# The opening and norm stages as one program, with 1 MB weight pieces and row products in four column groups

## The edit

The opening stage and pre_stage become one program. Each group of 512 columns now arrives as four pieces of 1 MB (four of the 16 rows of each partition) in a ring of five, and the groups are taken in the order 4, 0, 5, 1, 6, 2, 7, 3, so that a group of scale columns is followed by the shift columns of the same features. All eight are row products on TensorE. The stationary operand is now 32 columns wide (two vectors, the rest zero), and the four matmuls of a piece write to four groups of 32 rows of one PSUM bank, which are added when the row is turned: a matmul with a 0/1 matrix of two columns in place of the transpose. ScalarE copies the rows out in place of VectorE. After each pair of groups four feature blocks are normalised, scaled, shifted and split, and their gate matmuls stand behind the next groups' products. All blocks now take one form (gain with the norm on VectorE, shift with the split). Token, square and row buffers lie over memory that is written later by the split values. The deleted pre_stage is shown only in part.

```diff
-def opening_stage(nc, a, consts, cols, mod, vec, x_all, x_inv, c_act):
...
+def opening_stage(nc, a, consts, cols, vec, x, x_inv, c_act, c_pad, u, tok, rows, sq, sum_sq, w_small, w_parts, h_dram, raw):
     GROUP = 4
     WIDE = GROUP * P
     TILES = TOK // P
-    RING = 3
-    KINDS = ["rows", "sums", "rows", "rows", "sums", "rows", "rows", "rows"]
+    RING, ROWS_IN = 5, 4
+    PIECES = KD // ROWS_IN
+    GROUPS = [4, 0, 5, 1, 6, 2, 7, 3]
...
+    x_ctx, x_lat = x
+    regions = [(0, CTX, vec["gain_c"], vec["shift_c"]), (CTX, LAT, vec["gain_l"], vec["shift_l"])]
...
-        w = [sb(f"w{i}", KD, WIDE) for i in range(RING)]
...
+        w = [sb(f"w{i}", ROWS_IN, WIDE) for i in range(RING)]
+        eps = sb("eps", 1)
...
-        acc = [ctx.enter_context(nc.psum_tensor(f"mod_acc{i}", [2, WIDE], F32)) for i in range(2)]
-        mod_p = ctx.enter_context(nc.psum_tensor("mod_p", [P, MB, 2], F32))
+        acc = [ctx.enter_context(nc.psum_tensor(f"mod_acc{i}", [P, WIDE], F32)) for i in range(2)]
+        mod_p = ctx.enter_context(nc.psum_tensor("mod_p", [P, 2 * KD, 2], F32))
...
             sp.dma_start(c_in[:, 0, :], a["c"].rearrange("b (p k) -> (b p) k", k=KD)).then_inc(c_loaded, 16)
             sp.dma_start(c_in[:, 1, :], a["c_ctx"].rearrange("(p k) -> p k", k=KD)).then_inc(c_loaded, 16)
-            for n in range(len(KINDS)):
-                if n >= RING:
-                    used(sp, n - RING)
-                sp.dma_start(w[n % RING][:], w_v[:, :, n * WIDE:(n + 1) * WIDE]).then_inc(w_in[n % RING], 16)
+            for m, g in enumerate(GROUPS):
+                for j in range(PIECES):
+                    n = m * PIECES + j
+                    if n >= RING:
+                        sp.wait_ge(piece_done, n - RING + 1)
+                    sp.dma_start(w[n % RING][:], w_v[:, j * ROWS_IN:(j + 1) * ROWS_IN, g * WIDE:(g + 1) * WIDE]).then_inc(w_in[n % RING], 16)
+                if m == 1:
+                    at = 0
+                    for part in w_parts:
+                        n = part.shape[1]
+                        sp.dma_start(w_small[:, :, at:at + n], part.rearrange("(k p) n -> p k n", p=P)).then_inc(small_in, 16)
+                        at += n
+            sp.wait_ge(copied, 4 * TILES)
+            sp.dma_start(h_dram.rearrange("b p t -> p b t"), x_lat[:]).then_inc(kept, 16)
+            sp.wait_ge(kept, 16)
...
-            def product(n):
-                m = count("rows", n)
-                pe.wait_ge(w_in[n % RING], 16 * (n // RING + 1))
+            def product(m):
+                if m == 0:
+                    pe.wait_ge(c_set, 1)
                 if m >= 2:
                     pe.wait_ge(row_set, m - 1)
-                for k in range(KD):
-                    last = pe.matmul(acc[m % 2][:, :], c_act[:, k, :], w[n % RING][:, k, :], start=(k == 0), stop=(k == KD - 1))
-                last.then_inc(row_ready, 1)
-            def row_out(n):
-                m = count("rows", n)
+                for j in range(PIECES):
+                    n = m * PIECES + j
+                    pe.wait_ge(w_in[n % RING], 16 * (n // RING + 1))
+                    for kk in range(ROWS_IN):
+                        last = pe.matmul(acc[m % 2][kk * B32:(kk + 1) * B32, :], c_pad[:, j * ROWS_IN + kk, :], w[n % RING][:, kk, :],
+                                         start=(j == 0), stop=(j == PIECES - 1))
+                    last.then_inc(piece_done, 1)
+            def row_out(m):
                 pe.wait_ge(row_set, m + 1)
+                if m == 0:
+                    pe.wait_ge(sel_set, 3)
+                if m == 1:
+                    pe.wait_ge(cols_set, len(ROWS))
+                if m >= 2:
+                    pe.wait_ge(vec_set, m - 1)
                 for b in range(GROUP):
-                    last = pe.transpose(mod_p[:, n * GROUP + b, :], mod_row[:, m % 2, b * P:(b + 1) * P], ident[0:2, 0:2])
+                    last = pe.matmul(turned_rows[m % 2][:, b, :], mod_row[:, b * P:(b + 1) * P], sel[:], start=True, stop=True)
                 last.then_inc(row_turned, 1)
-            def col_out(n):
-                m = count("sums", n)
-                pe.wait_ge(others_in, 16 * (len(consts) - 1))
-                pe.wait_ge(col_sum, 2 * KD * (m + 1))
-                for b in range(GROUP):
-                    for t in range(2):
-                        last = pe.matmul(mod_p[:, n * GROUP + b, t:t + 1], col_acc[:, t, b * P:(b + 1) * P], ones[:, 0:1],
-                                         start=True, stop=True)
-                last.then_inc(col_ready, 1)
+            def gates(ks):
+                for k in ks:
+                    pe.wait_ge(lo_set, k + 1)
+                    for r, (t0_, n, _, _) in enumerate(regions):
+                        out, (hi, lo) = gate_sums[r][0:GATES, 0:n], u[r]
+                        pe.matmul(out, small_hi[:, k, :], hi[:, k, :], start=(k == 0), stop=False)
+                        pe.matmul(out, small_hi[:, k, :], lo[:, k, :], start=False, stop=False)
+                        last = pe.matmul(out, small_lo[:, k, :], hi[:, k, :], start=False, stop=(k == KD - 1))
+                return last
             for i in range(TILES - 2):
                 turn(i)
-            pe.wait_ge(c_set, 1)
-            for n in range(len(KINDS)):
-                if KINDS[n] != "rows":
-                    continue
-                m = count("rows", n)
-                product(n)
-                if m > 0:
-                    row_out(max(i for i in range(n) if KINDS[i] == "rows"))
-                if m < 2:
-                    turn(TILES - 2 + m)
-                if m == 2:
-                    col_out(1)
-                if m == 3:
-                    pe.wait_ge(rows_in, 16 * n_rows)
-                    for t in range(len(ROWS)):
-                        if t >= 4:
-                            pe.wait_ge(cols_set, 4)
-                        pe.transpose(cols_p[:, t % 4, :], rows[:, t, :], ident[:]).then_inc(cols_ready, 1)
-                if m == 4:
-                    pe.wait_ge(others_in, 16 * (len(consts) - 1))
-                    pe.wait_ge(added, TILES)
-                    pe.matmul(wide[0][:].rearrange("p k t -> p (k t)"), ones[:], sum_sq[:, 0:512], start=True, stop=True)
-                    pe.matmul(wide[1][:].rearrange("p k t -> p (k t)")[:, 0:TOK - 512], ones[:], sum_sq[:, 512:TOK], start=True, stop=True
-                              ).then_inc(sums_ready, 1)
-                    col_out(4)
-            row_out(len(KINDS) - 1)
+            product(0)
+            turn(TILES - 2)
+            row_out(0)
+            turn(TILES - 1)
+            pe.wait_ge(rows_in, 16 * n_rows)
+            for t in range(len(ROWS)):
+                if t >= 4:
+                    pe.wait_ge(cols_set, 4)
+                pe.transpose(cols_p[:, t % 4, :], rows[:, t, :], ident[:]).then_inc(cols_ready, 1)
+            product(1)
+            row_out(1)
+            pe.wait_ge(others_in, 16 * (len(consts) - 1))
+            pe.wait_ge(added, TILES)
+            pe.matmul(wide[0][:].rearrange("p k t -> p (k t)"), ones[:], sum_sq[:, 0:512], start=True, stop=True)
+            pe.matmul(wide[1][:].rearrange("p k t -> p (k t)")[:, 0:TOK - 512], ones[:], sum_sq[:, 512:TOK], start=True, stop=True
+                      ).then_inc(sums_ready, 1)
+            product(2)
+            row_out(2)
+            product(3)
+            row_out(3)
+            pe.wait_ge(small_lo_set, 1)
+            for m in range(4, len(GROUPS)):
+                product(m)
+                row_out(m)
+                if m % 2 == 0:
+                    gates(range(4 * (m // 2 - 2), 4 * (m // 2 - 1)))
+            gates(range(4 * (len(GROUPS) // 2 - 2), KD)).then_inc(gates_ready, 1)
+            pe.wait_ge(rows_set, len(regions))
+            for m in range(CHUNKS):
+                last = pe.transpose(gates_turned[:, m * GATES:(m + 1) * GATES], gate_rows[0:GATES, m * P:(m + 1) * P], ident[0:GATES, 0:GATES])
+            last.then_inc(rows_turned, 1)
...
+            def row(m):
+                act.wait_ge(piece_done, PIECES * (m + 1))
+                if m >= 1:
+                    act.wait_ge(row_turned, m)
+                act.activation(mod_row[:], acc[m % 2][:, :], ACT.Copy).then_inc(row_set, 1)
+            def high(ks):
+                for k in ks:
+                    act.wait_ge(vec_set, 2 * (k // GROUP) + 2)
+                    act.wait_ge(normed, k + 1)
+                    for (at, n, _, shift), (hi, _) in zip(regions, u):
+                        ins = act.activation(hi[:, k, :], ring[:, k % SLOTS, at:at + n], ACT.Identity, bias=shift[:, k:k + 1])
+                    ins.then_inc(hi_set, 1)
             for i in range(TILES):
                 if i >= 2:
...
                     act.wait_ge(c_loaded, 32)
-                    act.activation(c_act[:].rearrange("p k w -> p w k"), c_in[:], ACT.Silu).then_inc(c_set, 1)
+                    act.wait_ge(cleared, 1)
```

(213 more changed lines are left out.)

116 lines of the change are left out of this document (10 added, 106 removed).

## The program it belongs to

```python
def rms_norm(x, w):
    y = xf * lax.rsqrt(jnp.mean(xf * xf, axis=-1, keepdims=True) + EPS)
    return (y * w.astype(jnp.float32)).astype(x.dtype)
...
    c_act = jax.nn.silu(c)
    cc_act = jax.nn.silu(c_ctx)
        mod_lat = c_act @ w_ada[l] + b_ada[l]
        mod_ctx = cc_act @ w_ada[l] + b_ada[l]
...
    shift_l, scale_l, gate_l = jnp.split(mod_lat, 3, axis=-1)
    shift_c, scale_c, gate_c = jnp.split(mod_ctx, 3, axis=-1)
    u_l = rms_norm(h_lat, pre_w) * (1 + scale_l[:, None]) + shift_l[:, None]
    u_c = rms_norm(h_ctx, pre_w) * (1 + scale_c) + shift_c
    z_l, xbc_l, dt_l, qkv_l, b_l, a_l = _split_proj(u_l @ w_in)
    z_c, xbc_c, dt_c, qkv_c, b_c, a_c = _split_proj(u_c @ w_in)
```

## Where the time went without the edit

| what | us |
| --- | --- |
| median of 3 runs | 4014.65 (4012.24 to 4020.4) |
| span of the profiled execution | 4017.9 |
| TensorE busy, of the span | 3635.5 (90%) |
| VectorE busy, of the span | 1998.8 (50%) |
| ScalarE busy, of the span | 1513.7 (38%) |
| DMA over the span | 109 GB/s |

### Profiler output for the unedited kernel

One profiled execution on the slowest core, in us unless ns is written; L12 is line 12 of the kernel. 1 busy time (PEld: TensorE's weight loads), 2 busy tenths in 40 slices (PEclk: granted clock), 3 DMA queues, 4 the chain that ended last, 5 costly groups with the idle time before them and its releaser, 6 DMA issues. The chain is left out here.

```text
span 4017.9 us, 50439 instructions
## 1 busy us (share of the span) xinstructions
PE 3635.5 (90%) x20182; PEld 2995.2 (75%) x20182; DVE 1998.8 (50%) x3101; ACT 1513.7 (38%) x2512; POOL 430.6 (11%) x334
## 2 busy tenths in 40 slices
PE   6699999899647679999999879999999899989998
PEld 2288888787546558778888768787899788867786
DVE  6554555464567533555555553445533344444454
ACT  1322222244545343455655642323222344432332
POOL 1000000042221000011101140020000000013011
PEclk8899999899878889999999989999999999999999
DMA  9344343223232253233322253335755667633332
GB/s 353 123 159 130 103 134 108 87 54 104 97 100 83 64 160 102 89 111 90 94 84 82 61 160 97 92 97 90 121 118 116 103 107 105 108 87 115 92 91 88
DMA packets 585417, 437.91 MB, mean 109 GB/s; under 512 B 63734, under 2 KB 519874, under 8 KB 583904
## 3 DMA queue, kind: packets, MB, share of 16 engines
q1 hardware_dynamic: 578272, 414.88, 39.4%
q10 hardware_dynamic: 6048, 19.14, 1.2%
q0 software_dynamic: 864, 0.67, 0.1%
HBM read 381.31 MB, written 53.26 MB: 108 GB/s over the span
## 5 line engine op out<-in xcount | busy, mean ns | idle before, releaser
L1913 DVE TENSOR_TENSOR w_lo<-w,w_hi 128x512 fp32r<-128x512 f32 x446 | 303.7, 697 | 598.3 <-ACT w_hi L1906 598.3
L1906 ACT ACTIVATE w_hi<-w 128x512 fp32r<-128x512 f32 x446 | 272.8, 626 | 586.0 <-PE od_acc L1892 177.5
L3670 PE MATMUL ta_acc<-ta_x_hi,w_hi 128*128 128x512 f32 x1024 | 404.5, 395 | 13.6 <-DVE ta_x_lo L3810 8.2
L3780 DVE TENSOR_TENSOR w_lo<-w,w_hi 128x512 fp32r<-128x512 f32 x260 | 207.4, 800 | 407.2 <-ACT w_hi L3698 405.5
L3671 PE MATMUL ta_acc<-ta_x_lo,w_hi 128*128 128x512 f32 x1024 | 401.8, 392 | 0.0
L3672 PE MATMUL ta_acc<-ta_x_hi,w_lo 128*128 128x512 f32 x1024 | 401.4, 392 | 0.0
L3698 ACT ACTIVATE w_hi<-w 128x512 fp32r<-128x512 f32 x260 | 164.1, 631 | 507.0 <-PE ta_acc L3672 474.9
L1890 PE MATMUL od_acc<-od_u_hi,w_hi 128*128 128x512 f32 x768 | 306.1, 399 | 11.3 <-DVE w_lo L1913 10.5
L1890 PE MATMUL ev_acc<-ev_u_hi,w_hi 128*128 128x512 f32 x680 | 282.6, 416 | 31.2 <-DVE ev_u_lo L2637 19.7
L1892 PE MATMUL od_acc<-od_u_hi,w_lo 128*128 128x512 f32 x768 | 300.4, 391 | 0.0
L1891 PE MATMUL od_acc<-od_u_lo,w_hi 128*128 128x512 f32 x768 | 300.3, 391 | 0.0
(11 more groups left out here) (640 smaller groups left out, 8081.8 us busy)
## 6 DMA issues: line engine op xcount, KB each, us to landing
w<-in_o_w_in_dram SPq DMA_DIRECT2D x260, 256.0 KB, 8.1
p_w<-in_w_in_dram SPq DMA_DIRECT2D x72, 512.0 KB, 4.9
w<-in_e_w_in_dram SPq DMA_DIRECT2D x144, 256.0 KB, 2.9
mod_w<-in_w_ada_dram SPq DMA_DIRECT2D x8, 4096.0 KB, 23.9
w<-in_ple_gate_w_dram SPq DMA_DIRECT2D x128, 256.0 KB, 2.8
gate_w<-in_w_ada_dram SPq DMA_DIRECT2D x16, 1024.0 KB, 6.0
z_w<-in_w_in_dram SPq DMA_DIRECT2D x64, 256.0 KB, 2.9
w<-in_e_w_out_dram SPq DMA_DIRECT2D x64, 256.0 KB, 2.8
```

The lines of the kernel that those rows point to most:

```text
L1906: act.activation(self.w_hi[m % self.ring][:], self.w[m % self.ring][:], ACT.Copy).then_inc(self.hi_set, 1)
L1913: eng.tensor_tensor(self.w_lo[m % self.ring][:], self.w[m % self.ring][:], self.w_hi[m % self.ring][:].bitcast(F32), ALU.subtract).then_in ...
L3670: pe.matmul(bank, hi, hi_x[:, k, :], start=(k == 0), stop=False)
L3780: dve.tensor_tensor(w_lo[m % RING][:], w[m % RING][:], w_hi[m % RING][:].bitcast(F32), ALU.subtract).then_inc(lo_set, 1)
```

## Measured

Faster: a run takes 1.5% less time than it did.

| kernel | median us | ratio to the kernel before |
| --- | --- | --- |
| before | 4017.53 (4 runs) | |
| after | 3959.01 (3957.27 to 3965.14, 4 runs) | 0.9854 [0.984, 0.9868] |

The changed kernel is 58.5 us faster. The span of its profiled execution is 3956.3 us.

A forecast was written before the change was run, and what follows sets the result against it. It took DMA transfers to bound the changed opening stage: last piece near 110 us, stage end near 125, plus 7.0 us gives 132 against 198, 66 us saved less 2 for unseen waits: 3951 us, range 3938 to 3978.

The forecast's parts named there:

- Between 120 and 140 us the rate is 76 GB/s, because buffers are handed back late: Opening stage before the change: 4 MB buffers return only after 13.89 us of products or VectorE's sums, holding transfers to 76 GB/s.
- Four column groups run a product four times as fast: Row products on TensorE: a piece, a quarter product, takes 0.9 us with groups together, 3.5 us in turn.
- If the groups run one after another, about 30 us are saved: Rival for the row products: pieces take 3.5 us each, 111 us behind the first at 27 us; near 3985 us; no chance given.
- Then the transfers set the pace: Changed opening stage: DMA needs 2.7 us per 1 MB piece against 0.9 us of matmuls, so it sets the pace.
- The norm's work on VectorE for four blocks: Norm inside the weight stream: 9.7 us for four blocks, fitting in the 21 us of two groups.
- The last piece lands near 110 us: End of the weight stream: all loads at 395 GB/s take about 104 us; start and short stalls bring it near 110.
- 15 us from the last piece to the end of the stage: Stage tail: product, row and columns 3 us, last four blocks 7, gate rows and turning 4; stage ends near 125 us.
- The 7.0 us to the first projection matmul stay: Between stage end and the projection's first matmul: the 7.0 us there remain unchanged.
- the sum was 132 us: Projection's first matmul: stage end near 125 us plus 7.0 us, against 198 before, so 66 us saved.
- waits not seen: Whole kernel: 2 us taken off the 66 us saving as an allowance, giving 3951 us.
- Small pieces: Weight transfers of the opening stage: a 1 MB piece holds a quarter of a product and takes 2.7 us to load.

## Afterwards

### Why the prediction was right

The prediction said 3951 us, a saving of about 64 us of 4015; 3959.0 was measured, 58.5 us below 4017.5 in the same comparison. The direction, the size and most of the steps held. One reading of the kernel before was wrong, and one term of the sum was too small.

**Main cause.** The change moved the projection's first matmul from 198.4 to 141.2 us. Two traces show where. The last of the weights landed at 124.7 us before and at 117.5 after, 7.2 us sooner. The last product ended 25.4 us behind that before (at 150.1) and 4.1 after (at 121.6): 21.3 us. The stage ended 41.2 us behind the last product before (at 191.4) and 12.3 after (at 133.9): 28.9 us. So most of the gain is not a faster stream; it is that little is left to do when the stream ends.

Kernels between the two show what brought it. With the column groups alone in the kernel before, the first matmul came at 172.4 us (26.0 us saved), and the last product ended at 122.7. With pieces of 1 MB, one program, and all eight products on TensorE, but the norm still behind them, it came at 165.4 us (7.0 us more; these three are not separated). With the norm inside the stream it came at 141.2 us (24.2 us more). Taken out of the changed kernel, the column groups cost 51.1 us, more than any other part: with everything else in place the first matmul came at 192.3 us, only 6.1 us better than before, because TensorE, at 13.9 us a product, then set the pace. The groups are the condition for the rest in this form of the kernel, which has TensorE make all eight products. What pieces and overlap give without column groups, if two products stay on VectorE as before, no run shows.

**"Between 120 and 140 us the rate is 76 GB/s, because buffers are handed back late": a wrong reading.** All weights were in at 124.7 us, and from 124 to 136 us the kernel before moved 1 GB/s because nothing was left to load. Buffers did come back late earlier (2 GB/s between 104 and 112 us), but the stream lost less by it than the prediction supposed: with 110 us for the last piece after the change it would have won 15 us, and it won 7.2. The forecast did not suffer from it, as it was added up from the stream after the change and not from the rate before.

**"Four column groups run a product four times as fast": right.** It had been inferred from tiny 32 x 32 matmuls of a later stage. In the changed kernel a product of 32 records takes 3.64 us; with all matmuls in one group and everything else the same it takes 13.92 us, a factor of 3.8. The Trainium skill, page "TensorEngine Tiling (Array Packing)", section "Theoretical Speedup", gives up to 4x when the small dimension is at most 32; the two durations here agree.

**"If the groups run one after another, about 30 us are saved": a rival that was priced too low.** The kernel whose products run in one group saved 5.3 us (4015.2 against 4020.5). The prediction had counted 111 us of products in a row; they took 114.0 us, with gaps of 34 us between them for turning, rows, gate matmuls and a wait for VectorE.

**"Then the transfers set the pace": right, but by less than the sum supposed.** In the changed kernel the transfers run at 358 to 392 GB/s from 60 to 120 us. With a quarter of the weights loaded the first matmul came 15.0 us earlier: so the transfers do bind, but the chain of rows, columns, norm and gate matmuls takes 17.4 us for a pair of groups even then, where the transfers need 21.5. The norm's work on VectorE for four blocks, 9.7 us in the prediction, took 9.8.

**"The last piece lands near 110 us": this term was too small.** The sum took 41 MB at 395 GB/s and 6 us for the start and short stalls; the last piece landed at 117.5 us. The largest loss lies between 40 and 60 us, where 286 GB/s were moved: against 395 GB/s that is 5.5 us, by estimate. Three things stand in that stretch. The two transfers of gate weights (256 KB each), counted by their bytes alone, took 14.6 us to issue (29.6 to 44.2 us) in the queue of the weights, and the next piece, whose buffer was free from 28.9 us, was issued behind them. Between 41.6 and 47.2 us TensorE turned the constants' rows and waited 4.6 us in it for VectorE, and no piece was used up. From 53.1 us it waited for a row that ScalarE copied only at 55.0, behind small functions that wait for VectorE, and its third product began at 60.2. With the last two orders changed, the next two products came 5 us earlier each and the first matmul 2.6 us (one run), but between 42 and 48 us that kernel moved only 165 GB/s, as the changed kernel did (157). What the gate weights' place in the queue costs is not measured.

**"15 us from the last piece to the end of the stage": right in the total, by parts that cancel.** The prediction's parts, 3, 7 and 4 us, add up to 14. It took 16.4 us (117.5 to 133.9). The product with its row and columns took 5.8 us instead of 3, because TensorE was busy with the gate matmuls of four blocks until 118.0 us and made the whole product behind the last piece, not its last quarter. From there to the last gate matmul it was 8.1 us instead of 7: TensorE had eight blocks behind the last product, not four (8.6 us, from 123.3 to 131.9). The gate rows and their turning took 2.1 us instead of 4. The store of the tokens, issued at 105.9 us, landed at 128.2 and held nothing up.

**"The 7.0 us to the first projection matmul stay": right.** It was 191.4 to 198.4 before and 133.9 to 141.2 after.

So the sum was 132 us for the first matmul and 141.2 was measured: 9 us, 7.5 of it in the term for the stream. The total was missed by 8 us. Some 5 of them are saving that did not come, less than 9 because 2 us had been set aside for waits not seen, and because what lies behind the first matmul varies by a few us between executions. The other 3 are the kernel before itself, which ran at 4017.5 us in this comparison and at 4014.65 when the prediction was made.

**"Small pieces": worth little alone.** Pieces of 2 MB in a ring of two put the first matmul at 148.2 us, 7.0 us later than 1 MB pieces in a ring of five. In its stretch from 40 to 60 us the smaller stock in flight let the transfers fall to 211 GB/s, against 286. Pieces and ring were changed together, so which of the two costs the 7 us is not separated.

### What to carry to other kernels

Where the stationary operand has two live columns, pad it to 32, spread the contraction over four column groups of one PSUM bank, and let the matmul that turns the row also add the four parts: here a product went from 13.9 us to 3.6. With the rest of the change in place but all matmuls in one group, and TensorE making all eight products, the first matmul behind the stage came 6 us earlier; on top of column groups the rest gave 31. When a stage waits for a stream, look first at when the last byte lands, and count what is left to do behind it: here that was 50 of the 57 us. Do not take a low transfer rate for a wait before you have seen that something was left to load. When a stage is said to be bound by its transfers, cut the transfers to a quarter once: the time that then remains is the chain behind them, and here it was only 15 us away.

### What the runs showed of the hardware

- Short lines cost more than their bytes. The two transfers of gate weights are 256 KB each, in lines of 32 columns x 4 = 128 bytes. Between 42 and 48 us, with both of them and at most two pieces of weights in flight, the changed kernel moved 157 GB/s with its DMA engines 0.89 busy; between 26 and 30 us, before they were issued, it moved 416 at 1.05:

```profile
26.00:30.00 4.00, 2.86 (x28) 0.65 (x20) 4.00 (x6) 1.91 (x1) 0.00 (x0) 1.00 1.05 416
42.00:48.00 6.00, 1.38 (x7) 0.39 (x9) 5.07 (x7) 1.92 (x2) 0.00 (x0) 0.75 0.89 157
```

  The Trainium skill, page "DMA: Bandwidth & Descriptors", section "Specifications", puts the least transfer for full rate at 512 bytes; these two stretches agree with it in kind.

- Such a transfer can also hold up the queue that it is issued in. Issuing the two took 6.0 and 8.5 us, where a piece of 1 MB took 0.37 at the median:

```profile
L956 SPq DMA_DIRECT2D w_small<-in_w_in_dram x2: 6021/7253/8485, 29.6 to 35.7; - x2
```

  In the kernel that loads a quarter of the weights it was 0.4 and 3.8 us, so the length depends on what else is under way.

- TensorE's clock was lower between the short products. In the changed kernel the granted clock was 0.77 and 0.74 in the stretches from 80 to 120 us; with all matmuls in one column group it was 1.00 from 60 to 160. The first four gate blocks began at the lower of the two levels (0.50 of full, 1.2 GHz), after products between whose matmuls the engine had waited for pieces of weights, and it rose to 1.00 while they ran:

```profile
88.00:92.00 4.00, 4.00 (x15) 2.78 (x14) 3.72 (x11) 0.00 (x0) 0.00 (x0) 0.50 1.05 387
94.00:98.00 4.00, 3.95 (x34) 0.94 (x32) 0.00 (x0) 0.00 (x0) 0.00 (x0) 1.00 0.93 311
```

```profile
91.12 0.63 PE L1010 MATMUL mod_wide<-u_hi,mod_small_lo 128*64 128x512 f32 x1
...
93.98 0.40 PE L1010 MATMUL mod_wide<-u_hi,mod_small_lo 128*64 128x512 f32 x1
```

  The same matmul takes 0.63 us at the lower level and 0.40 at the higher. Four blocks between two products took 6.7 us so (87.7 to 94.4), while eight blocks at the higher clock took 8.6 us at the end (123.3 to 131.9). What this cost the stage no run shows. Up to 118.0 us, half a us after the last piece had landed, four such blocks, mostly at the lower clock, kept the last product waiting.

- A record of a matmul in a column group is as long as one alone (0.59 us at the higher clock, with four groups and with one), while 32 of them take 3.64 us with four groups and 13.92 with one: the gain shows in the busy time of the group, not in the duration of an instruction.
